# Three edits to a hybrid decoder step: first projections by halves of the contraction, a sum moved behind four evictions, a gather in two pieces

**Profile.** One profiled execution on the slowest core, in us unless ns is written; L12 is line 12 of the kernel. 1 busy time (PEld: TensorE's weight loads), 2 busy tenths in 40 slices (PEclk: granted clock), 3 DMA queues, 4 the chain that ended last, 5 costly groups with the idle time before them and its releaser, 6 DMA issues.

```text
span 1266.8 us, 18611 instructions
## 1 busy us (share of the span) xinstructions
PE 1207.6 (95%) x7576; PEld 586.0 (46%) x7576; DVE 327.3 (26%) x640; ACT 272.6 (22%) x504; POOL 91.6 (7%) x73
## 2 busy tenths in 40 slices
PE   6999999999999999999999999999899989999996
PEld 5887789875443333333333343333333333333332
DVE  1046497466411111111111111011111111111112
ACT  3144243320312021111211112020212111111112
POOL 0162003712000000000000000000000000000001
PEclk9999999999999999999999999999999999999999
DMA  9889450157999999999999999999999999999995
GB/s 316 185 272 304 140 204 12 38 190 305 372 395 428 426 428 427 428 426 428 428 427 427 428 427 427 428 428 427 428 428 427 428 428 428 427 429 427 427 427 214
DMA packets 52862, 458.92 MB, mean 362 GB/s; under 512 B 7220, under 2 KB 10972, under 8 KB 28212
## 3 DMA queue, kind: packets, MB, share of 16 engines
q1 hardware_dynamic: 49812, 451.54, 87.0%
q0 software_dynamic: 2192, 6.00, 1.9%
q10 hardware_dynamic: 784, 0.28, 0.1%
HBM read 453.95 MB, written 3.82 MB: 361 GB/s over the span
## 4 chain that ended last, share of the span: by engine, by line
PE 60%; DMA 32%; DVE 4%; ACT 2%; POOL 1%; issue 1%; SPq 0%; DVEq 0%; ACTq 0%; POOLq 0%
PE ps L1936 21%; DMA work<-in_w_gate_up 14%; PE ps L1957 10%; PE ps L1445 10%; DMA ring<-in_w_down 7%; DMA ring<-in_w_gate_up 7%; DMA work<-in_w_down 4%; PE ps L1913 3%; PE ps L1873 3%; PE ps L1778 2%; PE ps L1882 2%; DVE work L942 2%; DVE ring L942 1%; PE ps L1421 1%; PE ps L1945 1%; PE ps L1765 1%
## 5 line engine op out<-in xcount | busy, mean ns | idle before, releaser
L1936 PE MATMUL ps<-ring,work 128*64 128x512 f32 x1232 | 279.0, 597 | 14.5 <-DMA ring<-in_w_gate_up 14.5
L1936 PE MATMUL ps<-work 128*64 128x512 f32 x816 | 185.2, 596 | 11.6 <-DMA work<-in_w_gate_up 11.6
L1936 PEld LDWEIGHTS ps<-ring,work 128*64 128x64 f32 x1232 | 84.4, 137 | 183.1 <-issue 158.0
L1445 PE MATMUL ps<-work,ring 128*128 128x264 f32 x672 | 156.7, 392 | 2.3 <-ACT work L568 2.2
L1957 PE MATMUL ps<-ring,work 128*64 128x512 f32 x624 | 141.1, 596 | 3.5 <-DMA ring<-in_w_down 2.9
L1445 PEld LDWEIGHTS ps<-work,ring 128*128 128x128 f32 x672 | 127.7, 192 | 28.2 <-issue 6.2
L1335 DVE TENSOR_SCALAR work<-ps 128x512 f32<-128x512 f32 x32 | 22.1, 691 | 432.8 <-PE ps L1936 432.8
L1936 PEld LDWEIGHTS ps<-work 128*64 128x64 f32 x816 | 56.5, 137 | 123.0 <-issue 111.2
L1957 PE MATMUL ps<-work 128*64 128x512 f32 x400 | 90.9, 596 | 2.7 <-DMA work<-in_w_down 2.4
L1353 DVE SCALAR_TENSOR_TENSOR work<-work 128x512 f32<-128x512 f32 x32 | 24.0, 751 | 249.1 <-ACT work L798 249.1
L1957 PEld LDWEIGHTS ps<-ring,work 128*64 128x64 f32 x624 | 42.6, 137 | 98.8 <-issue 85.8
(11 more groups left out here) (274 smaller groups left out, 923.9 us busy)
## 6 DMA issues: line engine op xcount, KB each, us to landing
ring<-in_w_gate_up SPq DMA_DIRECT2D x77, 2048.0 KB, 42.7
work<-in_w_gate_up SPq DMA_DIRECT2D x51, 2048.0 KB, 39.4
ring<-in_w_down SPq DMA_DIRECT2D x39, 2048.0 KB, 42.2
work<-in_w_down SPq DMA_DIRECT2D x25, 2048.0 KB, 43.7
ring<-in_w_in SPq DMA_DIRECT2D x5, 3072.0 KB, 17.3
ring<-in_w_out SPq DMA_DIRECT2D x1, 4096.0 KB, 13.5
ring<-in_w_in SPq DMA_DIRECT2D x2, 1536.0 KB, 8.8
ring<-in_cache_k SPq DMA_DIRECT2D x16, 192.0 KB, 7.9
```

Of the source, the lines that this page charges most:

```text
L1445: last_ = mm(psum(job, T), w, hT[:, k, :], start=k == 0, stop=k == KD - 1)
L1936: last = mm(PS[bnk][g * 64:g * 64 + 64, :], lhs, UNIT[n % HOMES][:, w0 + base + g * 512:w0 + base + (g + 1) * 512], start=False, stop=k == ...
```

**Starting point.**

| what | value |
|---|---|
| median of 3 runs | 1270.98 us (1269.49 to 1273.2) |
| the profiled execution's own time | 1268.58 us |
| its span | 1266.8 us |
| TensorE (PE) busy | 1207.6 us, 95% |
| VectorE (DVE), ScalarE (ACT), GpSimd (POOL) busy | 26%, 22%, 7% |
| the chain that ended last | PE 60%, DMA 32%, DVE 4%, ACT 2%, POOL 1% |
| transfers in the first fortieth of the span (31.7 us) | 316 GB/s |

**Reference program.**

```python
h = rmsnorm(x, ln1)
proj = h @ w_in                                   # 1024 x 5376
o_a = attend(q, k, v)                             # bias rows from rel_bias
wkv_T, y = rwkv_scan(wkv0, rh, decay, kh, vh, kk, a)   # state [value, key]
mixed = sigmoid(gate_a) * (o_a @ w_branch_a) + sigmoid(gate_b) * (o_b @ w_branch_b)
x = x + mixed @ w_out
top_v, top_i = lax.top_k(rmsnorm(x, ln2) @ w_router + b_router, 4)
# for every expert: gate, up = xb @ w_gate_up[e] + b_gate_up[e]; act @ w_down[e] + b_down[e]
x = x + moe(rmsnorm(x, ln2), ...)
y = rmsnorm(x, ln_f)
```

**Change tried.** Seven edits in one diff. (1) `pr0`, `pr1` and `pr2` run first over slices 0 to 3 of `hT` and then over slices 4 to 7, in three banks; each half waits for its own evictions; the jobs `par` and `ssT` come after `pr2`. (2) ScalarE evicts `ln1T` after the second row block's statistics, and VectorE interleaves normalising with the evictions of the first halves. (3) The load of the constant matrices (0.79 MB) comes behind the bias loads, and TensorE waits for it later. (4) The samples' first sum `sample_sum("y", 0)` stands behind the four evictions of `X2` and `X2T`. (5) GpSimd waits for that sum before it writes its source again rather than before it loads the second round. (6) The late half gather is issued in two pieces of two slices each, at units `k == 2` and `k == 4`, evicted by two ScalarE instructions; the second piece is waited for at `k == 6`. (7) The counts of `xg_full` and `xgT_out` follow (three pieces to a pair).

```diff
-    jobs += pr(0, 1) + ["par", "ssT"] + pr(2, 3) + ["bvp", "bvs"] + ...
+    jobs += pr(0, 2) + ["par", "ssT"] + pr(3, 3) + ["bvp", "bvs"] + ...
 # SyncE
-            load(WORK[:, 128:EARLY], A["c_mats"][:, 128:EARLY], "ld_mats")
             load_win(1)
...
             load(log_s[:64], A["c_log_s"], "ld_bias")
+            load(WORK[:, 128:EARLY], A["c_mats"][:, 128:EARLY], "ld_mats")
 # ScalarE
-                if m == 0:
+                if m == 1:
                     evacuate("ln1T", parT[:, P_LN1:P_LN1 + 8], psum("ln1T", 8))
...
-            def gathered(half, count, b):
+            def gathered(half, count, b, c=slice(0, 4)):
                 act.wait_ge(S_("xg_full"), count)
-                nc.scalar.activation(XG[:, half, :, :, OWN:SLOT],
-                                     PS[b][:, :].rearrange("p (c e s) -> p c e s", c=4, e=2)[:, :, :, OWN:SLOT], ACT.Copy)\
+                nc.scalar.activation(XG[:, half, c, :, OWN:SLOT],
+                                     PS[b][:, :].rearrange("p (c e s) -> p c e s", c=4, e=2)[:, c, :, OWN:SLOT], ACT.Copy)\
                   .then_inc(S_("xgT_out"), 1)
...
-                    gathered(1, pr * 2 + 2, BY)
+                    gathered(1, pr * 3 + 2, BY, slice(0, 2))
+                    gathered(1, pr * 3 + 3, BY, slice(2, 4))
 # GpSimd
                 pool.wait_ge(S_("ld_svec"), 16 * 16)
+                if q:
+                    pool.wait_ge(S_("s_y"), q)
                 tt = nc.gpsimd.tensor_tensor
...
-                pool.wait_ge(S_("s_y"), q + 1)
+                pool.wait_ge(S_("s_t2"), q + 1)
                 pool.wait_ge(S_("st_S"), 32 * (q + 1))
+            pool.wait_ge(S_("s_y"), 2)
 # VectorE
+            normalised(0)
+            normalised(1)
+            after(dve, "ln1T")
+            first_half(0)
+            normalised(2)
+            first_half(1)
+            first_half(2)
...
-            sample_sum("y", 0)
             each("X2", lambda pr, p: tt(aA[:, pr], aA2[:, pr], p, ALU.subtract))
             each("X2T", lambda pr, p: tt(aI[:, pr], aA2T[:, pr], p, ALU.subtract))
+            sample_sum("y", 0)
 # TensorE
-            after(pe, *[f"hT{m}{g}" for m in range(NM) for g in range(2)])
+            def project_halves(first, last):
+                pe.wait_ge(S_("ld_win0a"), 16)
+                for g in range(2):
+                    after(pe, *[f"hT{m}{g}" for m in range(NM)])
+                    for n in range(first, last + 1):
+                        if g == 0:
+                            give(f"pr{n}")
+                        for k in range(4 * g, 4 * g + 4):
+                            last_ = mm(psum(f"pr{n}", T), WIN[0][:, k, n * 128:(n + 1) * 128], hT[:, k, :], start=k == 0, stop=k == KD - 1)
+                        if g:
+                            done(last_, f"pr{n}")
...
-            project(0, 1)
+            project_halves(0, 2)
...
-            project(2, 3)
-            pe.wait_ge(S_("ld_mats"), 16)
+            project(3, 3)
...
-                        gather(1, BY)
-                    if e_ == 0 and k % 4 == 0:
-                        pe.wait_ge(S_("xgT_out"), pr * 2 + 1 + k // 4)
+                        gather(1, BY, (0, 1))
+                    if e_ == 0 and k in (0, 4, 6):
+                        pe.wait_ge(S_("xgT_out"), pr * 3 + (1, 2, 3)[max(0, k // 2 - 1)])
+                    if e_ == 0 and k == 4:
+                        gather(1, BY, (2, 3))
```

More of the change, by code:

```diff
@@ L98, in psum_jobs @@
     pr = lambda first, last: [f"pr{n}" for n in range(first, last + 1)]
-    jobs += pr(0, 1) + ["par", "ssT"] + pr(2, 3) + ["bvp", "bvs"] + pr(4, 4) + ["qn"] + pr(5, 8)
+    jobs += pr(0, 2) + ["par", "ssT"] + pr(3, 3) + ["bvp", "bvs"] + pr(4, 4) + ["qn"] + pr(5, 8)
     jobs += [f"kn{m}" for m in range(NM)] + pr(9, 12) + [f"vn{m}" for m in range(NM)] + pr(13, 13) + ["s0", "s1"]
@@ L584, in natural @@
                     evacuate(f"{name}{m}", dst[:ROWS[m], m, :], psum(f"{name}{m}", 512, parts=ROWS[m]))
-            project(0, 1)
+            project(0, 2)
             evacuate("par", parT[:, 8:P_N], psum("par", P_N)[:, 8:P_N])
             evacuate("ssT", ssT, psum("ssT", NB, CR).rearrange("p b c -> p c b"))
-            project(2, 4)
+            project(3, 4)
             evacuate("qn", qn[:NB, :], psum("qn", 512, parts=NB))
@@ L814, in _ @@
                     act_transposed(pr * 2)
-                    gathered(0, pr * 2 + 3, BX)
+                    gathered(0, pr * 3 + 4, BX)
                     sigmoid(pr * 2 + 1)
@@ L949, in _, with normalised @@
             V.ready(v.memset(eps, 1e-6), "eps", 1)
-            for m in range(NM):
+            def normalised(m):
                 n = ROWS[m]
@@ L954, in _, with first_half @@
                 V.ready(v.tensor_scalar(XS[:n, m, :], X[:n, m, :], rs1[:n, m:m + 1], None, ALU.mult), "xs", m + 1)
-            after(dve, "ln1T")
-            for m in range(NM):
+            def first_half(m):
                 n = ROWS[m]
@@ L1359, in _ @@
                     ex0 = dve.snap(pair * 2)
-                    dve.wait_ge(S_("xg_full"), it0 + 2)
+                    dve.wait_ge(S_("xg_full"), pr * 3 + 3)
                     for n in range(4):
@@ L1540, in _ @@
             after(pe, "pv0", "pv1")
+            pe.wait_ge(S_("ld_mats"), 16)
             give("sv")
@@ L1868, in _, with gather @@
             done(mm(rk[:, 2, :], C["ones"], selr[:, 1, :], start=False, stop=True), "rk")
-            def gather(half, b):
-                for c in range(4):
+            def gather(half, b, cs=range(4)):
+                for c in cs:
                     for m in range(2):
@@ L1977, in expert_pair @@
                 down(i, 0, landed, range(4, KD))
-                pe.wait_ge(S_("xgT_out"), pr * 2 + 3)
+                pe.wait_ge(S_("xgT_out"), pr * 3 + 4)
                 act_T(pr * 2 + 2)
```

**After the run.** The kernel needs nearly the same time, 0.32% less.

| | before | changed |
|---|---|---|
| median of 20 runs | 1271.83 us (1268.65 to 1275.5) | 1267.37 us (1264.64 to 1268.95) |
| ratio to before | | 0.9968, 95% interval 0.9959 to 0.9977 |
| span of the profiled execution | 1266.8 us | 1263.9 us |

The interval stands for a gain of 2.9 to 5.2 us, with 4.1 us at its middle. The 20 runs of the kernel before lie in two groups, ten from 1268.65 to 1270.98 us and ten from 1272.68 to 1275.5 us; those of the changed kernel lie in one. This turns out to be part of the answer.

What follows compares the result with a forecast made beforehand. The prediction took the start of the transfer-paced expert stage as the bound: 3.0 us (head) plus 1.5 us (scan) make 4.5 us, so 1270.98 - 4.5 = 1266.5 us, range 1262.5 to 1270.3 us.

Steps and rivals of the forecast that it cites:

- The expert stage passes a lead on and adds nothing: Expert stage: transfers at 428 GB/s set the pace, so the 4.5 us gained ahead passes through to the stream's start.
- The split of the late gather: Inside the expert stage: issuing the late gather in two pieces was given 0 us.
- The first projections start near 12.2 us: Head: halves of the contraction and earlier transposes start the projections 3.1 us earlier than 15.29 us.
- the slow first products would keep their cost: Head: the first projections are slow, 9.65 us for two, and that cost should stay.
- The bias rows are the next bound: Head: rows come some 2.5 us earlier, to about 28.9 us, TensorE at about 29.3 us; the gain barely survives.
- The scan gives 1.5 us: Scan: with the sum behind the four evictions, TensorE's 1.56 us wait for X2 goes; gain 1.5 us.
- the 3 us expected: Head: the gain left once the bias rows bound the earlier start, 3 us.
- the predicted gain of 4.5 us: Whole kernel: 3.0 us from the head plus 1.5 us from the scan, giving 1266.5 us.

Runs made afterwards that it cites:

- the scan edits alone: The kernel before with only the samples' first sum behind the four evictions and GpSimd's moved wait: 1267.82 us, ratio 0.9974.
- the head alone: The kernel before with only the first three projections by halves, the normalising order and the constant matrices behind the bias loads: 1267.94 us, ratio 0.9979.

**Why the prediction held, and where one of its terms was mis-sized.**

The main cause of the measured gain (ratio 0.9968, interval 0.9959 to 0.9977) is that TensorE reaches the expert stage earlier, by two separate savings ahead of it: about 3 us at the head, and in the scan 1.5 us to about 5.5 us, depending on the execution. In the two profiled executions TensorE's lead was 3.91 us at the load of the output weights, just ahead of the expert stage.

- The expert stage passes a lead on and adds nothing: held to within about 1 us. From the load of the output weights to that of the last norm's weights, late in the expert stage, the kernel before took 943.75 us and the changed one 944.83 us. Over the eight kernels profiled it lay between 943.75 and 944.83 us, although they entered it at anything from 266.45 to 276.89 us.
- The split of the late gather is worth 0 us: no gain is shown, and a small cost is likely. Alone it measured 1.0002 (0.9989 to 1.0015). It lengthens a pair on TensorE from 54.26 to 54.61 us, but from 768 us (before) and 780 us (changed) on TensorE waits for the weights in any case. Up to the end of the span the four profiled kernels with the old gather took 996.4 to 996.8 us from the output weights' load, and the four with the split one 997.2 to 998.1 us. That is some 0.9 us more, which is also most of what the profiled pair lost of its 3.91 us; what in the split costs it stays open.
- The first projections start near 12.2 us instead of 15.29 us: held, at 12.11 us. That the slow first products would keep their cost missed a little: the three took 12.54 us, where the kernel before took 9.65 us for the first two and half of 7.30 us for the third, 13.3 us in all.
- The bias rows are the next bound, and moving 0.79 MB behind them saves the gain: held, and the margin was the other way round. The forecast had the rows ready at 28.9 us and TensorE there at 29.3 us; TensorE was there at 28.7 us and waited 0.85 us for rows that were ready at 29.5 us, 1.9 us earlier than before instead of 2.5 us. The head still brought 2.94 of the 3 us expected. With that load put back ahead of them the kernel measured 0.9994 (0.9984 to 1.0004), 3.3 us worse by the ratios. In its trace TensorE, which came there 1.8 us earlier still, stood still for 4.64 us, the granted clock had a mean of 0.61 to 0.62 from 31 to 40 us, and the 16 products behind the bias products took 6.09 us instead of 3.83 us; 1.00 is the upper of the clock's two levels (2.4 GHz), and a mean between 0.5 and 1 is time at both. The Trainium skill, "TensorE: Matmul & The Clock Gate", section "What's actually happening", says that the low clock of 1.2 GHz is the default and that activity releases it. The trace agrees with the second part: 1.00 before the pause, 0.61 after it, and 1.00 again behind 40 us, when TensorE had gone on working.
- The scan gives 1.5 us: held where the samples' vectors land early, and far too small where they land late; this is the mis-sized term. The forecast took TensorE's wait of 1.56 us from one execution of the kernel before. In another execution of the same code up to there the vectors landed 2.5 us later, the wait was 4.77 us, the products behind it ran at a lowered clock (3.37 us instead of 2.08 us), and the expert stage began 4.2 us later. From the writing of the vectors to the output weights' load the old order took 74.0 us in both traces with early vectors and 78.5 us in this one. The new order took 72.5 us with early vectors, and 72.6 and 73.0 us with late ones, the 73.0 us being the changed kernel's own. So the edits are worth 1.5 us in the first case and about 5.5 us in the second. With the scan edits alone the kernel measured 0.9974 (0.9962 to 0.9986), about 3.3 us, between the two.
- That the order of the sum is what lets GpSimd's lateness through was shown by lengthening GpSimd's first round by 1.9 us: by the ratios the old order lost 4.3 us (1.0034) and the new one nothing (0.9967, as without it); in the traces with late vectors the old one lost 2.6 us and the new one 0.7 us.

The 20 runs of the kernel before fall into ten up to 1270.98 us and ten from 1272.68 us, with medians 4.7 us apart, about what late vectors cost in the traces. That makes it likely, and does not prove, that these are the executions with early and with late vectors. In two other sessions, of 34 and 19 runs, 10 and 3 runs lay above 1271 us, and three of the 34 lay between the two groups. So the gain depends on how many runs of the kernel before fall into the longer group, and that the predicted gain of 4.5 us (1266.5 us) came out close to the measured one (4.1 us by the ratio, 1267.37 us) is partly luck.

Four things stay open. By the ratios the head alone (0.9979) and the scan alone (0.9974) add up to 6 us, more than the whole measured (2.9 to 5.2 us); by the medians of the same runs they add up to 3.1 us, so this may be scatter, but that was not settled. Why the 16 small loads land 2.5 us later in some executions was not tried; in the three traces with early vectors SyncE issued them within 5.5 us, and in the five with late ones within 6.2 to 7.6 us. And the changed kernel's runs still spread over 4.3 us, the five shortest at a mean granted clock of 0.998, the five longest at 0.996 or 0.997. That points to a stretch at the low clock in some executions, which the profiled one, among the five shortest, does not have; where it lies is not known. And the edits within the head (apart from the order of the loads) and the two within the scan were not run one by one.

**What to carry to other kernels.**

Where a stage is paced by transfers, look only for what brings its start forward, and check at its first load how much lead arrives. An in-order engine should not stand waiting for a slow helper ahead of an eviction that the main engine needs: move the wait behind the eviction, even if the one profile at hand shows a small cost, since the wait grows with every us that the helper is late (1.56 us in one execution, 4.77 us in another). When a start is brought forward, bring the next load that bounds it forward too, because a pause of TensorE can cost more than its length: behind one of 4.64 us the next 16 products took 6.09 us instead of 3.83 us.

**What the hardware showed that was not expected.**

- A pause of TensorE of 1.56 us left its granted clock at 1.00 (the products behind it took 2.08 us for 64). Pauses of 4.64, 4.77 and 6.77 us were each followed by a stretch with a mean granted clock of 0.61, 0.77 and 0.64, that is by some time at the lower level.
- VectorE slowed down beside GpSimd. Two of its sums of two SBUF operands took 1.53 us where GpSimd's multiplication ran beside the first for 0.26 us only, and 3.87 us where, with the vectors late, the next multiplication ran beside them. The Trainium skill, "GPSIMD Engine Reference", section "1. Specifications", says that GpSimd shares its SBUF interfaces with VectorE, with contention for VectorE instructions that have two SBUF inputs; the trace agrees with that, at 2.3 us here.
